# Narrowing the last stage of the first network to the token columns that its output keeps

**Profile.** One profiled execution on the slowest core, in us unless ns is written; L12 is line 12 of the kernel. 1 busy time (PEld: TensorE's weight loads), 2 busy tenths in 40 slices (PEclk: granted clock), 3 DMA queues, 4 the chain that ended last, 5 costly groups with the idle time before them and its releaser, 6 DMA issues. The chain is left out here.

```text
span 4005.7 us, 62023 instructions
## 1 busy us (share of the span) xinstructions
PE 3738.7 (93%) x26656; PEld 3221.2 (80%) x26656; DVE 2057.2 (51%) x3299; ACT 1394.1 (35%) x2153; POOL 99.6 (2%) x107
## 2 busy tenths in 40 slices
PE   8989998899889997999997799999999997799998
PEld 8989998788789996888876568888888875658886
DVE  6756654344366635443357554444443347655443
ACT  6534332455343323232225233223232225333321
POOL 0000000000000000000003000000000003100000
PEclk9999999999899998999987899999999997989999
DMA  3222232222122232333310013233233310012332
GB/s 137 68 85 85 90 94 65 71 64 65 48 75 89 89 88 72 96 97 97 96 45 2 22 58 100 95 94 101 95 98 96 96 56 2 23 48 95 100 92 76
DMA packets 87424, 307.03 MB, mean 77 GB/s; under 512 B 9696, under 2 KB 9824, under 8 KB 86896
## 3 DMA queue, kind: packets, MB, share of 16 engines
q1 hardware_dynamic: 87152, 303.08, 24.0%
HBM read 300.91 MB, written 2.13 MB: 76 GB/s over the span
## 5 line engine op out<-in xcount | busy, mean ns | idle before, releaser
L602 DVE TENSOR_TENSOR two_w_lo<-two_raw,two_w_hi 128x1024 fp32r<-128x1024 f32 (+1 forms) x344 | 412.7, 1200 | 848.3 <-ACT two_w_hi L593 845.3
L617 PE MATMUL psum<-two_x_hi,two_w_hi 128*128 128x512 f32 x1856 | 726.0, 391 | 28.4 <-DVE two_w_lo L602 28.4
L617 PE MATMUL psum<-two_x_lo,two_w_hi 128*128 128x512 f32 x1856 | 723.3, 390 | 0.0
L617 PE MATMUL psum<-two_x_hi,two_w_lo 128*128 128x512 f32 x1856 | 723.2, 390 | 0.0
L593 ACT CAST two_w_hi<-two_raw 128x1024 fp32r<-128x1024 f32 (+1 forms) x344 | 352.6, 1026 | 893.1 <-PE psum L617 888.2
L617 PEld LDWEIGHTS psum<-two_x_hi,two_w_hi 128*128 128x128 f32 x1856 | 349.1, 188 | 103.0 <-DVE two_w_lo L602 29.1
L1394 PE MATMUL psum<-one_x_hi,one_w_hi 128*128 128x264 f32 x1408 | 402.1, 286 | 23.1 <-DVE one_x_lo L1538 21.1
L617 PEld LDWEIGHTS psum<-two_x_lo,two_w_hi 128*128 128x128 f32 x1856 | 349.1, 188 | 74.0 <-issue 1.4
L617 PEld LDWEIGHTS psum<-two_x_hi,two_w_lo 128*128 128x128 f32 x1856 | 349.1, 188 | 72.3
L1394 PE MATMUL psum<-one_x_lo,one_w_hi 128*128 128x264 f32 x1408 | 401.0, 285 | 0.0
L1394 PE MATMUL psum<-one_x_hi,one_w_lo 128*128 128x264 f32 x1408 | 400.6, 285 | 0.0
(11 more groups left out here) (411 smaller groups left out, 6594.1 us busy)
## 6 DMA issues: line engine op xcount, KB each, us to landing
two_raw<-in_swi_in SPq DMA_DIRECT2D x176, 512.0 KB, 3.7
one_raw<-in_ffn_in SPq DMA_DIRECT2D x88, 512.0 KB, 3.6
two_raw<-in_swi_out SPq DMA_DIRECT2D x64, 448.0 KB, 3.3
two_raw<-in_mix_in SPq DMA_DIRECT2D x56, 512.0 KB, 3.7
one_raw<-in_attn_w SPq DMA_DIRECT2D x32, 512.0 KB, 3.8
two_raw<-in_swi_out SPq DMA_DIRECT2D x32, 512.0 KB, 3.5
one_raw<-in_ffn_out SPq DMA_DIRECT2D x32, 448.0 KB, 3.3
one_raw<-in_lru_w SPq DMA_DIRECT2D x24, 512.0 KB, 3.6
```

The source lines that it names most:

```text
L602: self.nc.vector.tensor_tensor(self.m.ws.lo[:, u % self.SLOTS, w], self.m.raw[:, u % self.RAW, w], self.m.ws.hi[:, u % self.SLOTS, w].bitc ...
L617: last = self.nc.tensor.matmul(self.m.ps[:, bank, :], a[:, u % self.SLOTS, w], b[:, k0 + k, :], start=(start and k == 0 and q == 0), stop= ...
```

**Starting point.**

| | us |
|---|---|
| time, median of 3 runs (lowest, highest) | 4016.59 (4015.89, 4021.63) |
| profiled execution: time | 4007.51 |
| profiled execution: span | 4005.7 |
| mean granted TensorE clock of that span | 0.953 |
| TensorE busy | 3738.7 (93%) |
| VectorE busy | 2057.2 (51%) |
| ScalarE busy | 1394.1 (35%) |
| layer 1 stage in the span | about 1075 to 1546 |

**Reference program.**

```python
def causal_dwconv(x, w, b):              # f_conv_w: width 3
    width = w.shape[0]
    xp = jnp.pad(x, ((0, 0), (width - 1, 0), (0, 0)))
    y = b
    for k in range(width):
        y = y + xp[:, k:k + length] * w[k]
    return y

def conv_ffn(x, w_in, conv_w, conv_b, w_out):
    h = causal_dwconv(x @ w_in, conv_w, conv_b)
    gate, val = h[..., :D_FF], h[..., D_FF:]        # D_FF = 2816
    return (jax.nn.gelu(gate) * val) @ w_out

def first_block(...):
    h = jnp.concatenate([meta, x], axis=1)          # 16 + 512 tokens
    for layer in range(2):
        if layer < 1:
            mix = recurrent_mixer(h, ...)
        else:
            k, v, c = shared_kv(h, kv_w, kv_f_b)
            mix = fox_mixer(h, b_w_in[j], b_w_out[j], k, v, c)
        h = layer_norm(DN_ALPHA * h + mix, ln1_g[layer], ln1_b[layer])
        ffn = conv_ffn(h, f_w_in[layer], f_conv_w[layer], f_conv_b[layer], f_w_out[layer])
        h = layer_norm(DN_ALPHA * h + ffn, ln2_g[layer], ln2_b[layer])
    return h[:, N_META:]                            # N_META = 16
```

**Modification.** In layer 1 only, three widths replace the 528 columns. The projection, the first norm, gate and value and the convolution work on columns 12 to 528 (516 columns, two halves of 258): the last 512 tokens, two more for the convolution's reach and two that make the number divisible. The way down and the last norm work on columns 16 to 528: 512 columns, one bank and one product for each weight tile and part in place of two halves. Layer 0 keeps 528 columns. The weights, the order of the work, the buffers and the waits are as they were.

```diff
-    HALF, IN = S1.width, 2 * FT
-    x = lambda k: m.x[:, k, :]
+
+
+    IN = 2 * FT
+    first = (0, 0) if l == 0 else (META - 4, META)
+    spans_of = [Span(T1 - f) for f in first]
+    x = lambda k, p: m.x[:, k, first[p]:T1]
+    inner, W = spans_of[0], T1 - first[0]
+    shift = first[1] - first[0]
     out_units, ffn_units = layer_units(d, l)
     units = out_units + ffn_units
     OU = len(out_units)
     U2 = OU + IN
     hidden = m.hid if l == 0 else m.outs
     spans = ((0, 6), (6, 12)) if l == 0 else ((0, 8),)
-    pads = [[m.pads[:, 2 * j + g, 0:T1 + 2] for g in range(2)] for j in range(2)]
-    convs = [[m.convs[:, 2 * j + g, :] for g in range(2)] for j in range(2)]
-    squares = [m.convs[:, j, :] for j in range(2)]
-    total, squared, rstd = [m.rows[:, j, :] for j in range(3)]
+    pads = [[m.pads[:, 2 * j + g, 0:W + 2] for g in range(2)] for j in range(2)]
+    convs = [[m.convs[:, 2 * j + g, 0:W] for g in range(2)] for j in range(2)]
+    squares = lambda j, p: m.convs[:, j, 0:spans_of[p].tokens]
+    total, squared, rstd = [lambda p, j=j: m.rows[:, j, 0:spans_of[p].tokens] for j in range(3)]
     mean = total
+    xs, hs = [Split(*[t[:, :, 0:W] for t in (y.hi, y.lo)]) for y in (m.xs, m.hs)]
...
-                    for h in range(2):
-                        cols = slice(h * HALF, (h + 1) * HALF)
+                    for h in range(span.banks):
+                        cols = slice(at + h * span.width, at + (h + 1) * span.width)
                         for q, (a, b) in enumerate(((m.ws.hi, src.hi), (m.ws.hi, src.lo), (m.ws.lo, src.hi))):
-                            last = nc.tensor.matmul(m.ps[:, bank + h, 0:HALF], a[:, u % 3, w], b[:, k0 + k, cols],
+                            last = nc.tensor.matmul(m.ps[:, bank + h, 0:span.width], a[:, u % 3, w], b[:, k0 + k, cols],
                                                     start=(start and k == 0 and q == 0),
                                                     stop=(stop and k == n - 1 and q == 2))
...
-                        multiply(u + len(parts) * t + n, 2 * (t % 2), src, a, n == 0, n == len(parts) - 1)
+                        multiply(u + len(parts) * t + n, 2 * (t % 2), src, a, n == 0, n == len(parts) - 1,
+                                 span=span, at=at)
...
             def sums(p):
                 pe.wait_ge(s["summed"], KT * (p + 1))
-                for h in range(2):
-                    last = nc.tensor.matmul(m.ps[:, 4 + h, 0:HALF], m.ones[:, :], total[:, h * HALF:(h + 1) * HALF],
-                                            start=True, stop=True)
+                span = spans_of[p]
+                half = lambda h: slice(h * span.width, (h + 1) * span.width)
+                for h in range(span.banks):
+                    last = nc.tensor.matmul(m.ps[:, 4 + h, 0:span.width], m.ones[:, :], total(p)[:, half(h)], start=True,
+                                            stop=True)
                 last.then_inc(s["sum_psum"], 1)
...
-            output(0, 0, hidden, spans)
+            output(0, 0, hidden, spans, spans_of[0], first[0])
             sums(0)
             pe.wait_ge(s["var_ready"], 1)
             for k in range(KT):
                 for u in range(3):
-                    multiply(OU + u, 2 * u, m.xs, 0, True, True, (k, k + 1), 0 if u == 0 else None)
-            multiply(OU + 3, 6, m.xs, 0, True, True)
+                    multiply(OU + u, 2 * u, xs, 0, True, True, (k, k + 1), 0 if u == 0 else None)
+            multiply(OU + 3, 6, xs, 0, True, True)
             for t in range(2, FT):
                 pe.wait_ge(s["emptied"], t - 1)
                 for g in range(2):
-                    multiply(OU + 2 * t + g, 4 * (t % 2) + 2 * g, m.xs, 0, True, True)
+                    multiply(OU + 2 * t + g, 4 * (t % 2) + 2 * g, xs, 0, True, True)
             pe.wait_ge(s["emptied"], FT - 1)
-            output(KT, U2, m.hs, THIRDS)
+            output(KT, U2, hs, THIRDS, spans_of[1], shift)
...
-                nc.scalar.activation(squares[t % 2], x(t), ACT.Square).then_inc(s["square"], 1)
+                nc.scalar.activation(squares(t % 2, o // KT), x(t, o // KT), ACT.Square).then_inc(s["square"], 1)
...
-                nc.scalar.copy(S1.sbuf(pads[j][0][:, 2:2 + T1]), S1.psum(m.ps, 4 * j)).then_inc(s["evacuated"], 1)
-                nc.scalar.copy(S1.sbuf(pads[j][1][:, 2:2 + T1]), S1.psum(m.ps, 4 * j + 2)).then_inc(s["emptied"], 1)
+                nc.scalar.copy(inner.sbuf(pads[j][0][:, 2:2 + W]), inner.psum(m.ps, 4 * j)).then_inc(s["evacuated"], 1)
+                nc.scalar.copy(inner.sbuf(pads[j][1][:, 2:2 + W]), inner.psum(m.ps, 4 * j + 2)).then_inc(s["emptied"], 1)
...
-                n = o + t
-                nc.vector.scalar_tensor_tensor(S1.sbuf(x(t)), S1.sbuf(x(t)), ALPHA, S1.psum(m.ps, 2 * (t % 2)), ALU.mult,
-                                               ALU.add).then_inc(s["out_ready"], 1)
+                n, p = o + t, o // KT
+                span = spans_of[p]
+                nc.vector.scalar_tensor_tensor(span.sbuf(x(t, p)), span.sbuf(x(t, p)), ALPHA, span.psum(m.ps, 2 * (t % 2)),
+                                               ALU.mult, ALU.add).then_inc(s["out_ready"], 1)
...
-                    own.then(nc.vector.tensor_tensor(x(k), x(k), mean, ALU.subtract))
+                    own.then(nc.vector.tensor_tensor(x(k, p), x(k, p), mean(p), ALU.subtract))
                     own.wait()
-                    nc.vector.tensor_tensor(x(k), x(k), rstd, ALU.mult).then_inc(s["scaled"], 1)
+                    nc.vector.tensor_tensor(x(k, p), x(k, p), rstd(p), ALU.mult).then_inc(s["scaled"], 1)
...
-                    own.then(nc.vector.tensor_scalar(c, pad[:, 0:T1], m.col(f"f_conv_w{l}_0", t + g * FT),
+                    own.then(nc.vector.tensor_scalar(c, pad[:, 0:W], m.col(f"f_conv_w{l}_0", t + g * FT),
                                                      m.col(f"f_conv_b{l}", t + g * FT), ALU.mult, ALU.add))
                     own.wait()
-                    own.then(nc.vector.scalar_tensor_tensor(c, pad[:, 1:1 + T1], m.col(f"f_conv_w{l}_1", t + g * FT), c,
+                    own.then(nc.vector.scalar_tensor_tensor(c, pad[:, 1:1 + W], m.col(f"f_conv_w{l}_1", t + g * FT), c,
...
```

More of the change, by code:

```diff
@@ L1381, in _, with multiply @@
         def _(pe):
-            def multiply(u, bank, src, k0, start, stop, tiles=None, ready=None):
+            def multiply(u, bank, src, k0, start, stop, tiles=None, ready=None, span=inner, at=0):
                 pe.wait_ge(s["w_lo"], u + 1)
@@ L1398, in multiply, with output @@
                     last.then_inc(s["unit_done"], 1)
-            def output(o, u, src, parts):
+            def output(o, u, src, parts, span, at):
                 for t in range(KT):
@@ L1407, in output @@
                             pe.wait_ge(s["hidden_lo"], b)
-                        multiply(u + len(parts) * t + n, 2 * (t % 2), src, a, n == 0, n == len(parts) - 1)
+                        multiply(u + len(parts) * t + n, 2 * (t % 2), src, a, n == 0, n == len(parts) - 1,
+                                 span=span, at=at)
             def sums(p):
                 pe.wait_ge(s["summed"], KT * (p + 1))
-                for h in range(2):
-                    last = nc.tensor.matmul(m.ps[:, 4 + h, 0:HALF], m.ones[:, :], total[:, h * HALF:(h + 1) * HALF],
-                                            start=True, stop=True)
+                span = spans_of[p]
[3 more added lines that the diff above has]
+                                            stop=True)
                 last.then_inc(s["sum_psum"], 1)
                 pe.wait_ge(s["squares_summed"], KT * (p + 1))
-                for h in range(2):
-                    last = nc.tensor.matmul(m.ps[:, 6 + h, 0:HALF], m.ones[:, :], squared[:, h * HALF:(h + 1) * HALF],
-                                            start=True, stop=True)
+                for h in range(span.banks):
+                    last = nc.tensor.matmul(m.ps[:, 6 + h, 0:span.width], m.ones[:, :], squared(p)[:, half(h)], start=True,
+                                            stop=True)
                 last.then_inc(s["sq_psum"], 1)
-            output(0, 0, hidden, spans)
+            output(0, 0, hidden, spans, spans_of[0], first[0])
             sums(0)
@@ L1443, in square @@
                     act.wait_ge(s["squares_summed"], o + t - 1)
-                nc.scalar.activation(squares[t % 2], x(t), ACT.Square).then_inc(s["square"], 1)
+                nc.scalar.activation(squares(t % 2, o // KT), x(t, o // KT), ACT.Square).then_inc(s["square"], 1)
             def root(p):
                 act.wait_ge(s["var_ready"], p + 1)
-                nc.scalar.activation(rstd, squared, ACT.Sqrt, bias=m.eps[:, 0:1]).then_inc(s["std_ready"], 1)
+                nc.scalar.activation(rstd(p), squared(p), ACT.Sqrt, bias=m.eps[:, 0:1]).then_inc(s["std_ready"], 1)
             def affine(p, name, k, split):
@@ L1452, in affine @@
                 if split:
```

(36 more changed lines are left out.)

**Forecast.** TensorE was taken to set the pace where the change acts; way down 9.1, gate and value 5.3, projection 1.0 and norms 1.0 us sum to 16.4 us less, giving 4000.2 us, range 3993 to 4008 us.

**Outcome.** The edit hardly moved the run time (-0.16%).

The kernel takes 4008.84 us (median of 20 runs, 4000.21 to 4015.39) against 4016.24 us before (20 runs, 4007.15 to 4022.85). The ratio is 0.9984 with a 95% interval of 0.9977 to 0.9992: about 6.4 us less, between 3.2 and 9.2. It is faster, but within 0.2%; the forecast was 16.4 us less and 4000.2 us.

What follows compares the result with a forecast made beforehand.

Steps and rivals of the forecast that it cites:

- one price: Products at two widths: 121.2 ns for 264 columns, 225.7 for 512, so 0.42 ns a column plus about 10 ns each.
- That TensorE bounds the stage and nothing takes its place: Gate, value and way down: TensorE busy practically every microsecond; last hidden tile and weights still in time for wide products.
- The wide products at 225.7 ns, the way down 9.1 us shorter: Way down: 1056 products of 264 columns (128.3 us) become 528 of 512 (119.2 us), 9.1 us less.
- Six columns less at 0.42 ns each, 5.3 us in gate and value: Gate and value: 2112 products lose 6 columns each at 0.42 ns a column, 5.3 us less.
- Projection 1.0 us and norms 1.0 us: Projection: 384 products lose 6 columns each, 1.0 us; two norms' VectorE rows shrink 2 and 3%, about 1.0 us together.
- The way to the other side, that the new starts would stream slower: 258-column halves at other offsets: 10 ns more for each of 2496 products, 25 us, about 4025 us; slower given 0.02.
- That the saving is carried to the end: Rest of the kernel: nothing else changes, so the whole 16.4 us saving was carried to the end.

**Why the forecast was two and a half times too large.**

**Main cause of the result.** TensorE sets the pace of layer 1's products, and fewer columns shorten it: from its first projection product to the first product of the second part the stretch fell from 482.34 to 472.98 us. The way down gave most, 5.9 us, since 1056 products of 264 columns at 121.5 ns became 528 of 512 at 231.7 ns. It came out at 9.4 us in place of the 16.4 forecast because the time of a product beyond its columns is not constant: the forecast took one price, 0.42 ns a column and some 10 ns for the product itself, from 264-column products of layer 1 and 512-column ones of the second part, and the new widths and layouts brought dearer products. End to end the kernel became 6.4 us faster by the ratio of the runs, with 3.2 to 9.2 us as the interval.

**That TensorE bounds the stage and nothing takes its place: right.** After the change it is busy for 100.00 of 100 us in the way down at a granted clock of 1.00. The last hidden tile, written at 1400.1 us, is not waited for, and the weights of the wide products keep up.

**The wide products at 225.7 ns, the way down 9.1 us shorter: the mechanism right, the size wrong.** The price came from products of 512 columns in the second part, which read from rows of 2048 bytes. Those of layer 1 start 16 bytes into rows of 2112 bytes and take 231.7 ns, so the term was 5.9 us. With the hidden tiles kept in rows of 2048 bytes and read from the row's start (the low part moved by 128 bytes with it), the same products took 226.7 ns, and the way down's output tile 14.96 us in place of 15.29: the layout is worth 5.0 ns on each of 528 products, 2.7 us. Starting at a multiple of 64 bytes in the long rows gave 0.3 us only. The remaining half microsecond of the miss is reading: 443 products counted in 100 us were taken as 225.7 ns each, but the count takes in those already running when the stretch begins, and the distance of their starts is 226.7 ns. For the same reason 990 products in 120 us were read as 121.2 ns, where the distance is 121.5; the forecast's 128.3 us for 1056 of them is the time at 121.5, and its own 121.2 make 128.0.

The Trainium skill, in "TensorE: Matmul & The Clock Gate", section "Back-to-back issue gap", puts the distance of isolated products at columns / 2.4 + 2.5 ns on the fast clock, 216 ns for 512 columns, and that in a stream of weight loads and products at about 131 ns. This case's traces agree with neither for float32 operands with a weight load for each product: 226.7 ns at best and 231.7 ns in the long rows, and the measurement decides. In "SBUF — State Buffer", section "Operand start alignment", it says an operand may start at any multiple of its element size, and that this is "about legality, not speed"; the trace agrees as to the first, and puts the speed of two legal layouts 5 ns a product apart.

**Six columns less at 0.42 ns each, 5.3 us in gate and value: the step that failed most.** They gave 1.5 us: 120.83 ns a product became 120.14, that is 0.7 ns and not 2.5. The slope holds over 18 columns: with fewer of the columns multiplied, at the same starts, a product took 119.7 ns at 258 columns and 112.1 at 240, 0.42 ns a column. But it was drawn between two groups that differed in layout as well as in width, and then used for a step of 6 columns, worth 2.5 ns, where what a product adds beyond its columns wandered by 1.4 ns: 10.8 ns at 264 columns, 12.2 at 258, 11.7 at 256, 12.1 at 240, all at the same starts. 1.4 ns of the 1.8 missing are that, and why it is so stays open; the other 0.4 came back when the second half's start was put back from byte 1032 to 1056 (11.53 to 11.49 us a tile). No floor and no step of eight columns is at work: at 256 columns the tile took 11.36 us and at 240 columns 10.77.

**Projection 1.0 us and norms 1.0 us: near.** The projection gave 0.7 us; the norms, the ends and the hand-over together 1.3 us, found by difference.

**The way to the other side, that the new starts would stream slower: the right suspect at about a seventh of its weight.** It was told as 10 ns on each of 2496 products of 258 columns, and a loss. What the start alone cost there was 0.4 ns; the dear products were the 528 of the way down, which that sentence left out, with 5.0 ns each. That is 0.9 and 2.7 us against the 25 of that sentence. With the 3.0 us that gate and value missed at unchanged starts and the half microsecond of reading, the deviations from the price took about 7 us of the 16.4 and not the whole. The forecast gave no range to the price between its two widths.

**That the saving is carried to the end: most of it, as far as the runs tell; not shown for all of it.** The medians differ by 7.4 us, the ratio says 3.2 to 9.2 us, and layer 1 gave 9.4, just above that. The stages of dense products stayed the same to 0.1 us. The second part's two mixer stages differ by up to 10.3 us between two traces with their instructions unchanged and a granted clock of 0.80 to 0.82, enough to hide the whole gain. Whether a microsecond or two is given back there because of the change, or only by chance, stays open. With both layouts put right, halves 264 columns apart and hidden tiles in rows of 2048 bytes, layer 1 gave 13.4 us and the ratio 0.9975 (0.9966 to 0.9985), which is 6 to 14 us.

**What to carry to other kernels.**

A price per product holds for its layout as much as for its width: take it from products with the same row length and start, and where a change moves the slice, expect some nanoseconds either way for each of thousands of products. For a cut of a few columns that is as large as the columns themselves; halving the number of products is the surer gain. Read the pace from the evictions that wait for TensorE; a count of products in a stretch takes in those already running at its start. When rows can be kept at 2048 bytes with the slice at their start, do so: here it gave 2.7 us over 528 products.

**What the runs showed of the hardware that was not expected.**

- Products of 512 float32 columns, each with its weight load, at a granted clock of 1.00: 226 to 227 ns from start to start where the streamed rows are 2048 bytes long, 225 to 242 ns (mean 231.7) where they are 2112 bytes, in a pattern that repeats with each output tile to about a nanosecond. In about half of the tile the distances also come back after 12 products, which are four hidden tiles, or 33 x 256 bytes of such rows. That would fit a cost that goes by the address of what is streamed; no run separates it, and what makes it was not found.
- With rows of 2112 bytes and 264 columns the mean beyond the columns was 10.8 ns in gate and value and 11.5 ns in the way down, lower than the 13.3 ns of the 512-column products in rows of 2048 bytes. So rows of 2112 bytes don't by themselves bring the 18.4 ns that the 512-column products had in them.
- In the eight traces, all with the same mixer stages, the first of these took 293.6 to 300.6 us and the second 296.6 us in the one of the kernel before and 300.0 to 306.9 us in the seven others, from the last product before to the first one after, while the stages of dense products agreed within 1.4 us, mostly within 0.2.
